# Two gate buffers in DRAM, five more up tiles and two more sparse steps at the hand-over to the dense experts

**Profiler page.** The page is one execution under the profiler, slowest core; times in us unless marked ns, Lnnn a source line. Parts: engine busy times, 40 slices in busy tenths (PEclk is TensorE's granted clock), DMA queues, the critical chain, the costliest instruction groups (busy, mean ns, idle before and its releaser), DMA issues. The chain is left out here.

```text
span 3634.1 us, 40345 instructions
## 1 busy us (share of the span) xinstructions
PE 3180.5 (88%) x13476; PEld 2220.9 (61%) x13476; DVE 2378.4 (65%) x5204; ACT 791.2 (22%) x1998; POOL 886.4 (24%) x864
## 2 busy tenths in 40 slices
PE   7967879698799999999688788787887999999996
PEld 6746668565466666666276566676555666666652
DVE  4666438987776666666647654489777666666665
ACT  2433322166000000000024333212660000000000
POOL 0013113156222222222200231131562222222222
PEclk9979789799899999999999887898998999999998
DMA  3101021589999999999731011215999999999996
GB/s 115 52 1 51 24 82 53 178 302 387 356 417 417 416 417 416 416 416 402 276 105 35 1 51 36 81 55 189 326 373 355 417 417 416 417 416 415 416 401 268
DMA packets 235344, 943.34 MB, mean 260 GB/s; under 512 B 19584, under 2 KB 85632, under 8 KB 164864
## 3 DMA queue, kind: packets, MB, share of 16 engines
q0 software_dynamic: 73728, 536.90, 36.3%
q1 hardware_dynamic: 95360, 370.31, 27.0%
q10 hardware_dynamic: 66048, 33.56, 3.1%
HBM read 904.52 MB, written 35.65 MB: 259 GB/s over the span
## 5 line engine op out<-in xcount | busy, mean ns | idle before, releaser
L2009 PE MATMUL bank<-peer_x_late,xT 128*128 128x256 f32 x4096 | 939.7, 384 | 91.8 <-ACT peer_acts_u L2085 49.0
L2009 PEld LDWEIGHTS bank<-peer_x_late,xT 128*128 128x128 f32 x4096 | 787.0, 193 | 304.1 <-issue 148.7
L2147 DVE CUSTOM_DVE_ANT_0 peer_slots<-peer_slots,wide 128x1024 f32<-128x1024 f32 x512 | 628.5, 1228 | 512.1 <-DMA peer_slots<-in_peer_uv,peer_rows 509.7
L1951 POOL DMA_INDIRECT peer_slots<-in_peer_uv,peer_rows x512 | 523.3, 1022 | 1457.3 <-DVE h L2164 1320.0
L2029 PE MATMUL bank<-ring,peer_acts_u 128*128 128x512 f32 x1280 | 587.8, 604 | 61.6 <-DVE peer_acts_u L2184 61.3
L2164 DVE SCALAR_TENSOR_TENSOR h<-peer_slots,peer_coef,h 128x1024 f32<-128x1024 f32 x404 | 518.1, 1282 | 7.2
L2029 PEld LDWEIGHTS bank<-ring,peer_acts_u 128*128 128x128 f32 x1280 | 245.8, 193 | 321.9 <-issue 309.4
L2029 PE MATMUL bank<-ring,wide 128*128 128x512 f32 x768 | 344.5, 593 | 2.7 <-DMA ring<-in_peer_uv 2.5
L2029 PEld LDWEIGHTS bank<-ring,wide 128*128 128x128 f32 x768 | 145.2, 190 | 154.7 <-issue 141.8
L2139 DVE TENSOR_TENSOR peer_hot<-iota,peer_picks 128x512 f32<-128x512 f32 x256 | 167.8, 701 | 54.5 <-PE bank L1998 43.4
L2085 ACT ACTIVATE peer_acts_u<-bank 128x256 f32<-128x256 f32 x160 | 60.4, 381 | 655.8 <-PE bank L2009 655.7
(11 more groups left out here) (465 smaller groups left out, 4013.3 us busy)
## 6 DMA issues: line engine op xcount, KB each, us to landing
xT<-in_peer_ut SPq DMA_DIRECT2D x256, 512.0 KB, 16.8
ring<-in_peer_uv SPq DMA_DIRECT2D x256, 512.0 KB, 16.3
peer_staging<-gates SPq DMA_DIRECT2D x32, 1024.0 KB, 18.8
ring<-in_w_in SPq DMA_DIRECT2D x48, 512.0 KB, 3.7
ring<-in_peer_wq SPq DMA_DIRECT2D x32, 512.0 KB, 3.6
gates<-ring ACTq DMA_DIRECT2D x16, 1024.0 KB, 16.7
gates<-peer_staging ACTq DMA_DIRECT2D x16, 1024.0 KB, 22.5
nsa_w<-in_cmp_w SPq DMA_DIRECT2D x2, 4096.0 KB, 12.2
```

The lines of the kernel that those rows point to most:

```text
L1951: nc.gpsimd.indirect_dma_start(out=p.slots[:, n % ROW_SLOTS, :], out_offset=None, in_=A["peer_uv"], in_offset=bass.IndirectOffsetOnAxis(ap ...
L2009: last = nc.tensor.matmul(k.bank[bank_of[j]][:, 0:DENSE], u_raw[:, j % U_RING, b * P:(b + 1) * P], p.x_late[:, b, :], start=b == 0, stop=b ...
L2147: nc.vector.tensor_tensor_reduce(out=u, in0=u, in1=k.wide[:, t, :], scale=1.0, scalar=0.0, op0=ALU.mult, op1=ALU.add, accum_out=p.dots[:, ...
```

**Timings so far.**

| what | value |
|---|---|
| median of 3 runs | 3636.61 us (3633.3 to 3636.69) |
| span of the profiled execution | 3634.1 us |
| PE busy | 3180.5 us (88%) |
| DVE busy | 2378.4 us (65%) |
| ACT busy | 791.2 us (22%) |
| POOL busy | 886.4 us (24%) |
| moved by DMA | 943.34 MB, mean 260 GB/s |

**Computes.**

```python
def peer_ffn(x, wq, keys, u, v):          # x: 512 tokens x 1024
    ...
    s1, i1 = lax.top_k(sc[:, :, 0], PEER_TOPK)      # 8 heads, 2 x 128 keys, top 16
    s2, i2 = lax.top_k(sc[:, :, 1], PEER_TOPK)
    ...
    top, pos = lax.top_k(cand, PEER_TOPK)           # 8 x 16 = 128 picks a token
    eidx = jnp.take_along_axis(cidx, pos, axis=-1)  # of 128 x 128 = 16384 experts
    gate = jax.nn.softmax(top, axis=-1)
    ...
        act = jax.nn.gelu(jnp.einsum('td,tkd->tk', xb, u[ib]))
        return jnp.einsum('tk,tkd->td', gb * act, v[ib])
```

**Patch.**

- The table of gates in DRAM becomes two tensors. `gates_first` holds the first eight tiles; `gates` holds the other 120 in the order of the store. A store of a group is now two DMAs (512 bytes and 7.5 KB in one piece a partition, where it was sixteen pieces of 512 bytes). The reload of chunk 0 stays one piece of 8 KB a partition; the other fifteen become sixteen pieces of 512 bytes a partition, where they were one of 8 KB.
- The hand-over has six beats, not four, with a sparse step in each. Up tiles run 23 ahead of the down tiles: 18 until the spreading ends, five more in the hand-over. Their activations lie in the two one-hot buffers (now one tensor), which are free once the last quad is spread; the ring of activations has 28 places, not 20.
- SP issues two more up loads before it waits for the stores, and two behind the first reload.

```diff
@@ -1616,9 +1616,11 @@
 LAG = 4
 BATCH = 2
 TILES = P
-ACTS = 20
 OWN_ACTS = 12
-RUN_AHEAD = 18
+FIRST_ACTS = 20
+ACTS = 28
+FIRST_AHEAD = 18
+RUN_AHEAD = 23
 GELU_LAG = 2
 U_RING = 4
 V_RING = 4
@@ -1628,15 +1630,18 @@
 GROUPS = DENSE // GROUP
 READ = 8
 STAGES = 4
-
-
-CHOOSE_AT = {2: 0, 3: 12, 1: 82}
+PER_STORE = 2 * 16
+
+
+CHOOSE_AT = {2: 0, 3: 12, 1: 84}
 PIECES = 12
-EXPS_AT = {2: 4, 3: 16, 1: 86}
+EXPS_AT = {2: 4, 3: 16, 1: 88}
 TURN_AT = {2: 12, 3: 24}
 KEEP_AT = {2: 13, 3: 25}
 QUADS_AT = 14
-TILES_AT = QUADS_AT + QUADS + 4
+SPREAD_END = QUADS_AT + QUADS
+GAP = 6
+TILES_AT = SPREAD_END + GAP
 BEATS = TILES_AT + TILES
 
 
@@ -1647,16 +1652,16 @@
     if beat <= chosen:
         return beat // 3
     first = chosen // 3
-    if beat <= TILES_AT - 4:
+    if beat <= SPREAD_END:
         return first + (beat - chosen) * 3 // 4
-    first += (TILES_AT - 4 - chosen) * 3 // 4
+    first += (SPREAD_END - chosen) * 3 // 4
     if beat <= TILES_AT:
-        return first + beat - (TILES_AT - 4)
-    first += 4
+        return first + beat - SPREAD_END
+    first += GAP
     return first + (min(beat, BEATS) - TILES_AT) * (STEPS - first) // TILES
 
 
-LAST_EARLY = TILES_AT - 5
+LAST_EARLY = SPREAD_END - 1
 EARLY = steps_until(LAST_EARLY + 1)
 DIAGONALS = 4
 LATE = 6
@@ -1666,8 +1671,10 @@
 
 def u_until(beat):
 
+    if beat <= SPREAD_END:
+        return max(0, min(FIRST_AHEAD, beat))
     if beat <= TILES_AT:
-        return max(0, min(RUN_AHEAD, beat))
+        return min(RUN_AHEAD, FIRST_AHEAD + beat - SPREAD_END)
     return min(TILES, RUN_AHEAD + beat - TILES_AT)
 
 
@@ -1886,9 +1893,13 @@
         own_acts = p.acts_u[:, :].rearrange("p (n t) -> p n t", t=DENSE)
         more_acts = k.wide[:, SPARSE:TT, :].rearrange("p a c -> p (a c)").rearrange("p (n t) -> p n t", t=DENSE)
 
+        spread_acts = p.hots[:, :, :].rearrange("p a c -> p (a c)").rearrange("p (n t) -> p n t", t=DENSE)
+
         def act_of(j):
 
             at = j % ACTS
+            if at >= FIRST_ACTS:
+                return spread_acts[:, at - FIRST_ACTS, :]
             return own_acts[:, at, :] if at < OWN_ACTS else more_acts[:, at - OWN_ACTS, :]
 
         def stage_of(g):
@@ -1902,7 +1913,7 @@
 
         bank_of, bank_before = {}, {}
         for j in range(TILES):
-            bank_of[j] = j % 2 if j < RUN_AHEAD else j % 4
+            bank_of[j] = j % 2 if j < FIRST_AHEAD else j % 4
             bank_before[j] = max([i for i in range(j) if bank_of[i] == bank_of[j]], default=None)
 
         @block.sync
@@ -1917,21 +1928,30 @@
                 if j >= V_RING:
                     sp.wait_ge(s["v_done"], j - V_RING + 1)
                 else:
-                    sp.wait_ge(stored[2 + j // 2], 16 * (GROUPS // STAGES))
+                    sp.wait_ge(stored[2 + j // 2], PER_STORE * (GROUPS // STAGES))
                 sp.dma_start(k.ring[:, j % V_RING, :], A["peer_uv"][bass.ds((l * TILES + j) * P, P), DM:2 * DM]).then_inc(v_in[j % V_RING], 16)
 
             def load_gates(c):
                 if c >= 2:
                     sp.wait_ge(s["gated"], READ * (c - 1))
-                sp.dma_start(near[:, c % 2, :, :, :].rearrange("p g j t -> p (g j t)"),
-                             p.gates[:, c:c + 1, :, :].rearrange("p a g n -> p (a g n)")).then_inc(g_in[c % 2], 16)
-            for j in range(RUN_AHEAD + U_RING - 1):
+                mine = near[:, c % 2, :, :, :]
+                if c == 0:
+                    sp.dma_start(mine.rearrange("p g j t -> p (g j t)"),
+                                 p.gates_first[:, :, :].rearrange("p g n -> p (g n)")).then_inc(g_in[0], 16)
+                else:
+                    at = slice((c - 1) * READ * GROUP, c * READ * GROUP)
+                    sp.dma_start(mine.rearrange("p g j t -> p g (j t)"), p.gates[:, :, at]).then_inc(g_in[c % 2], 16)
+            for j in range(FIRST_AHEAD + U_RING):
                 load_u(j)
             for j in range(V_RING):
                 load_v(j)
+            for j in range(FIRST_AHEAD + U_RING, RUN_AHEAD + U_RING - 3):
+                load_u(j)
             for n in range(STAGES):
-                sp.wait_ge(stored[n], 16 * (GROUPS // STAGES))
+                sp.wait_ge(stored[n], PER_STORE * (GROUPS // STAGES))
             load_gates(0)
+            for j in range(RUN_AHEAD + U_RING - 3, RUN_AHEAD + U_RING - 1):
+                load_u(j)
             for j in range(TILES):
                 if j % READ == 0 and j // READ + 1 < TILES // READ:
                     load_gates(j // READ + 1)
@@ -2082,6 +2102,8 @@
                 act.wait_ge(s["u_done"], j + 1)
                 if j >= ACTS:
                     act.wait_ge(s["v_done"], j - ACTS + 1)
+                elif j >= FIRST_ACTS:
+                    act.wait_ge(s["spread"], QUADS)
                 nc.scalar.activation(act_of(j), k.bank[bank_of[j]][:, 0:DENSE], ACT.Gelu_apprx_tanh).then_inc(s["gelus_u"], 1)
 
             def gates(q):
@@ -2096,14 +2118,16 @@
                 g = q // 4
                 act.wait_ge(s["spread"], q + 1)
                 if q % 4 == 0 and g >= STAGES:
-                    act.wait_ge(stored[stage_of(g)], 16 * (g // STAGES))
+                    act.wait_ge(stored[stage_of(g)], PER_STORE * (g // STAGES))
                 at = 4 * (q % 4)
                 nc.scalar.copy(spread_of(g)[:, :, at:at + 4],
                                k.bank[2 + q % 2][:, :].rearrange("p (j t) -> p j t", t=4)).then_inc(s["copied"], 1)
                 if q % 4 == 3:
                     act.wait_ge(s["copied"], q + 1)
-                    act.dma_start(p.gates[:, :, g:g + 1, :].rearrange("p c a n -> p c (a n)"),
-                                  spread_of(g).rearrange("p (c j) t -> p c (j t)", j=READ)).then_inc(stored[stage_of(g)], 16)
+                    act.dma_start(p.gates_first[:, g:g + 1, :].rearrange("p a n -> p (a n)"),
+                                  spread_of(g)[:, 0:READ, :].rearrange("p j t -> p (j t)")).then_inc(stored[stage_of(g)], 16)
+                    act.dma_start(p.gates[:, g:g + 1, :].rearrange("p a n -> p (a n)"),
+                                  spread_of(g)[:, READ:TILES, :].rearrange("p j t -> p (j t)")).then_inc(stored[stage_of(g)], 16)
             exps(0)
             for beat in range(BEATS):
                 for t in KEEP_AT:
@@ -2227,7 +2251,7 @@
         def sb(name, shape, dt=F32):
             return held.enter_context(nc.sbuf_tensor(name, shape, dt))
         p = Named()
-        p.gates = gates
+        p.gates_first, p.gates = gates
         p.best = sb("peer_best", [P, TT, 2 * HEADS, TOP])
         p.index = sb("peer_index", [P, TT, 2 * HEADS, TOP], U32)
         p.x_late = sb("peer_x_late", [P, DB, DENSE])
@@ -2257,8 +2281,8 @@
         p.dots = sb("peer_dots", [P, SPARSE, PICKS])
         p.coef = sb("peer_coef", [P, SPARSE, PICKS])
         p.picks = sb("peer_picks", [P, 3, DENSE])
-        p.hot1 = sb("peer_hot1", [P, HOTS, P])
-        p.hot2 = sb("peer_hot2", [P, HOTS, P])
+        p.hots = sb("peer_hots", [P, 2 * HOTS, P])
+        p.hot1, p.hot2 = p.hots[:, 0:HOTS, :], p.hots[:, HOTS:2 * HOTS, :]
         p.diagonal = sb("peer_diagonal", [P, DIAGONALS, P])
         p.staging = sb("peer_staging", [P, 2 * P * GROUP])
         p.acts_u = sb("peer_acts_u", [P, OWN_ACTS * DENSE])
@@ -2330,7 +2354,8 @@
         k.bank = [ctx.enter_context(nc.psum_tensor(f"bank{i}", [P, 512], F32)) for i in range(8)]
 
         k.row_in = [ctx.enter_context(nc.semaphore(f"row_in{n}")) for n in range(ROW_SLOTS)]
-        gates = nc.dram_tensor("gates", (P, TILES // READ, GROUPS, READ * GROUP), F32, kind="Internal").ap()
+        gates = (nc.dram_tensor("gates_first", (P, GROUPS, READ * GROUP), F32, kind="Internal").ap(),
+                 nc.dram_tensor("gates", (P, GROUPS, (TILES - READ) * GROUP), F32, kind="Internal").ap())
         make_constants(nc, k, A["x"])
         with nc.Fori(0, DEPTH) as l:
             with ExitStack() as held:
```

**Estimate beforehand.** The prediction took the DMA engines as the limit from mid-spreading to the layer's end. Its terms, 7 + 10 - 13 = 4 us gained a layer, 8 to 9 in all, gave 3628 us, range 3605 to 3653 us.

**Effect.** Run time stayed within half a per cent, up by 0.16%.

The changed kernel takes 3642.85 us (median of 20 runs), the kernel before 3637.09 us (20 runs beside them): a ratio of 1.0016, 95% interval 1.0009 to 1.0022. It is slower by 0.16%, 5.8 us (3 to 8), where I had forecast 9 us faster. The two profiled executions differ by 6.3 us (spans of 3634.1 and 3640.4 us).

A forecast was written before the change was run, and what follows sets the result against it.

The forecast's parts named there:

- the filled hole: Hand-over, about 930 to 950 us: up tiles, sparse steps and sooner-landing stores fill most of the DMA gap, about 7 us a layer gained.
- the short reloads: Dense stretch, where DMA alone sets the pace: fifteen reloads a layer take over the 512-byte pieces, 13 us a layer lost.
- I count 10 as gained: Spreading: stores losing 512-byte pieces save some 14 us a layer; with TensorE nearly full, 10 counted.
- The other side: Spreading held by TensorE and ScalarE: shorter stores give nothing, reloads cost 13, hole gives 7 a layer; 3649 us; slower 0.28.

**Why the prediction was wrong.**

The change acts in three stages of each layer: the spreading (gates are spread out, stored to DRAM, and rows for the sparse half are gathered), the hand-over (from the last copied quad to the first gated tile), and the dense stretch behind it. I had three terms a layer: the filled hole in the DMA traffic of the hand-over -7 us, the long stores in the spreading -10, the short reloads in the dense stretch +13. All changes of time below are ratios on 3637 us, for both layers together.

- **The main cause of the slower time: the short reloads.** The changed kernel with reloads in one 8 KB piece a partition, and nothing else changed (they fetch other tiles' gates), took 3616.75 us instead of 3642.85, 27 us less by the ratios; without the new hand-over the same edit was worth 33 us. Forecast: 26. The dense stretch is bound by DMA, 417 GB/s at full engines before; with short reloads it runs at 403 to 412 (379 GB/s for 10 us at the one reload looked at closely), and the stretch is 11 to 14 us longer a layer than with long pieces. This step held in its size and in what causes the loss, the short pieces. Beside the lower rate that I had priced, short reloads also held the next load of u at its issue for 7 to 21 us each; which of the two makes the loss was not separated.
- **The step that failed: "I count 10 as gained" a layer from the stores' long pieces in the spreading.** Long stores alone did not shorten the spreading in any kernel: 183 to 185 us in the mean of the layers, against 178 and 182 with short ones. I had priced the stores by the time of the DMA engines, as if most of what they free came back. It did not: between 760 and 900 us the engines' share fell from 1.03 to 0.95 and what they moved from 378 to 360 GB/s, so the freed time stood unused. Another limit stood close behind. DVE makes the one-hot matrices of the quads and the dot products of the gathered rows in one list, so where it waits for a row, the next quad waits too; the rows are asked for a few steps ahead. With long stores, they landed in 9.5 us instead of 8.1, and DVE's waits for them in the first layer rose from 12.5 to 26.9 us, about what ACT no longer lost at the stores (14.6 to 1.2 us). Issuing the gathers one step sooner, in the kernel with long pieces on both sides, cut the spreading from 184 to 175 us and the time by about 11 us, so the rows' landing is a cause, though not the whole one. That long stores delay the rows is shown by every pair of kernels that differ by the stores (8.1 to 8.4 us with short ones, 8.7 to 10.2 with long ones). That this delay is what ate the gain is argued from the size of the two waits: no run kept the rows' landing at 8 us beside long stores, and none asked for rows sooner beside short ones.
- **What the long stores gave instead.** They land earlier at the end of the spreading, and with the hand-over of before they shorten it from 30.4 to 21.3 us a layer. With long reloads beside them they were worth 13.5 us against the kernel before, 15 us in the kernels with the new hand-over; I had counted 20.
- **The hole.** It filled as forecast (418 and 387 GB/s for 294 and 200), but the new hand-over (five up tiles and two sparse steps more) was worth 6 us with the stores and reloads of before, 8 with long pieces on both sides and 14 with long stores and short reloads, where I had counted 14. It lengthens the stage by 7 to 9 us, which the dense stretch gives back: 8 to 10 us a layer. Much of the work is only moved: in the first layer the reload landed at 942.2 us, but TensorE was at up tiles until 943.1 and DVE at sparse steps, which waited for their rows, until the first gated tile at 945.3. How much remains is open between 0 and 7 us a layer: the stages of single profiles show 0 to 3, the times more.
- **Both gains came in smaller than counted.** The long stores and the new hand-over together were worth 21.5 us (the kernel with both and long reloads against the kernel before), where I had counted 20 + 14 = 34; that is 12.5 of the 14 us by which the forecast missed. The long stores' gain came in the hand-over, where the moved work's was to come too, but the two do not take it from each other: alone they were worth 13.5 and 6 us.
- **The sum.** Along one path of kernels: long stores alone (reloads long as before) -13.5, the new hand-over -8, short reloads +27, together +6. Such a path must end at the measured +5.8, so this shares the time out and does not check it. My sum had -20, -14 and +26.
- **The other side as I had told it** (the spreading held by TensorE and ScalarE, so that the shorter stores give nothing: 3649 us) had the sign and the right term, but the wrong reason: with the 960 KB stores left out the spreading fell from 184 to 159 us.

**What to carry to other kernels.**

When a table is written in one order and read in another, the short pieces fall on one side: put them in the stage that lighter transfers would not shorten, and keep the long ones in the stage that is bound by the DMA engines. Here that was the spreading, 182 us with short stores and 183 to 185 with long ones, against a dense stretch that short reloads lengthened by 11 to 14 us. A saving of DMA time counts in full only where DMA throughput sets the pace; where a few transfers in flight do, what matters is when each of them lands, and a neighbour in longer pieces can make it land later (8.1 to 9.5 us here). So price a stage by the wait that ends last in it, before and after.

**What the runs showed of the hardware.**

- Pieces of 512 bytes are not at full rate. Stores in them took 53.7 engine-us a MB, 39.9 with fifteen sixteenths of the bytes in 7.5 KB pieces; reloads in them made full engines move 379 GB/s in place of 416. The Trainium skill, "DMA: Bandwidth & Descriptors", section "Specifications", gives 512 bytes as the smallest transfer for line rate; this trace does not agree, and the measurement decides. The same page's section "Why small descriptors are slow (HBM only)" tells of a fixed overhead for every packet, which fits the sign.
- Issuing a store of 1 MB in 2048 pieces held ACT for 0.52 us in the median and for up to 11.85 us; 960 KB in 128 pieces of 7.5 KB never held it for more than 1.29 us. The reloads do the same to SP: issuing a load of u took 0.33 us in the median of all, but up to 21.1 us behind a reload in 2048 pieces, where none took over 0.54 us before. The views do not say what the issue waits for. The stores' issues of before, then of after (duration in ns, least, median, most):

```profile
L2105 ACTq DMA_DIRECT2D gates<-ring x16: 520/526/9199, 743.9 to 2692.3; - x16
L2105 ACTq DMA_DIRECT2D gates<-peer_staging x16: 520/521/11850, 769.8 to 2719.3; - x16
```

```profile
L2129 ACTq DMA_DIRECT2D gates<-ring x16: 445/450/1287, 746.7 to 2704.0; - x16
L2129 ACTq DMA_DIRECT2D gates<-peer_staging x16: 449/451/768, 772.9 to 2726.8; - x16
```

- The size of a queue's pieces changes how fast others are served: with long stores, stores landed sooner and gathered rows later. The Trainium skill, "DMA: Bandwidth & Descriptors", section "Queues, rings and completion order", says that each DMA engine takes turns between its queues by packets; the landing times agree with that in direction (stores 17 to 24 us, then 10 to 12; rows 8.1, then 9.5). No run shows that the turns are the reason.
